# Output projection, second token half: scaling on ScalarE, sum on GpSimd, mean by a ScalarE pass

## What was changed

For T 4 to 7, ScalarE multiplies the whole row tile x by ALPHA in place (four passes, ahead of its first `z_rstd`). VectorE does only the product with gate1; GpSimd adds it to x. The accumulator of `z_tile` falls away for these tiles, so the row sum is taken by one more ScalarE pass for each T (`z_sum`), and `z_mean` waits for it. The lists of ScalarE and VectorE around the switch are reordered. The two product buffers are now also guarded against GpSimd's reads. The first half (T 0 to 3) is as before.

```diff
--- before.py
+++ after.py
@@ -349,6 +349,8 @@
     o_out = [sig("o_out%d" % i) for i in range(2)]
 
     p_const = sig("p_const")
+    p_z1 = sig("p_z1")
+    a_zs = sig("a_zs")
 
     pe_unit = sig("pe_unit")
     pe_tr = sig("pe_tr")
@@ -421,6 +423,11 @@
         s_ = v_ev if on_dve(name) else a_ev
         return s_, s_.at(*name)
 
+    def z_ready(nb, T):
+
+        s_ = v_z1 if T < 4 else p_z1
+        return s_, s_.at("z", nb, T)
+
 
     def pool_prog(g):
         p_const.inc(g.memset(epst[:], EPS), "eps")
@@ -493,6 +500,13 @@
         def load_g(gr):
             after(*(("G", gr - 2, 15) if gr >= 2 else ("J", 15, 1)))
             load(w8_in[gr % 2], slot8[gr % 2], w_in, C_G + gr, "g", gr)
+
+        def z_add(nb, T):
+            n_ = WO.index((nb, T))
+            g.wait_ge(v_z1.h, v_z1.at("m", nb, T))
+            g.wait_ge(a_zs.h, a_zs.at("x", T))
+            cols = slice(nb * 512, (nb + 1) * 512)
+            p_z1.inc(g.tensor_tensor(out=x1[T][:, cols], in0=x1[T][:, cols], in1=ztmp[n_ % 2][:], op=ALU.add), "z", nb, T)
 
         def load_wo(nb, i, *event):
             load(w16_in[i], slot16[i], w_o, nb, *event)
@@ -565,9 +579,14 @@
         load_wo(2, 0, "wo", 2)
         after("wo", 0, 3)
         load_wo(3, 1, "wo", 3)
+        for T in range(4, 8):
+            z_add(1, T)
         after("wo", 1, 7)
         load_wo(0, 2, "wo", 0, "again")
         for j2 in range(22):
+            if j2 < 3:
+                for T in range(4, 8):
+                    z_add((2, 3, 0)[j2], T)
             if j2 == 4:
                 load_ada(20)
             load_f1(j2)
@@ -1657,6 +1676,11 @@
             r_out(7, p)
 
 
+        def z_sum(T):
+            a.wait_ge(p_z1.h, p_z1.at("z", 0, T))
+            a_zs.inc(act(jrow[:], x1[T], AF.Identity, accum_out=smt[T][:, 4:5]), T)
+            a.wait_ge(a_zs.h, a_zs.at(T))
+
         def z_rstd(T):
             a.wait_ge(v_mu.h, v_mu.at("z", T))
             a_ss.inc(act(jrow[:], x1[T], AF.Square, bias=smt[T][:, 5:6], accum_out=sdt[T][:, 0:1]), "z", T)
@@ -1680,9 +1704,12 @@
             if n_ >= 2:
                 a.wait_ge(v_act.h, v_act.at(*F1[n_ - 2]))
             else:
-                a.wait_ge(v_z1.h, v_z1.at("z", 0, 7))
+                a.wait_ge(p_z1.h, p_z1.at("z", 0, 7))
             a_sg.inc(act(sgb[n_ % 2][:], ps[2 * ((n_ + 1) % 2)], AF.Silu), j, th_)
 
+        for T in range(4, 8):
+            a.wait_ge(x1_in[T].h, x1_in[T].at("x"))
+            a_zs.inc(act(x1[T], x1[T], AF.Identity, scale=ALPHA), "x", T)
         z_rstd(0)
         z_rstd(1)
         x1_rstd(0)
@@ -1693,11 +1720,15 @@
         h2_copy(0)
         x1_rstd(3)
         h2_copy(1)
+        h2_copy(2)
+        z_sum(4)
+        z_sum(5)
+        h2_copy(3)
         z_rstd(4)
-        h2_copy(2)
+        z_sum(6)
         z_rstd(5)
+        z_sum(7)
         z_rstd(6)
-        h2_copy(3)
         z_rstd(7)
         x1_rstd(4)
         tables_silu()
@@ -2088,16 +2119,24 @@
             v.wait_ge(pe_unit.h, pe_unit.at("wo", nb, T))
             if n_ == 0:
                 v.wait_ge(g1_in.h, g1_in.at("row"))
+            if n_ >= 18:
+                sem, count = z_ready(*WO[n_ - 2])
+                v.wait_ge(sem.h, count)
             v_z1.inc(v.tensor_tensor(out=ztmp[n_ % 2][:], in0=ps[WO_BANK[nb, T]], in1=g1bc[:, cols], op=ALU.mult), "m", nb, T)
+            if T >= 4:
+                return
             v.wait_ge(x1_in[T].h, x1_in[T].at("x"))
             v.wait_ge(v_z1.h, v_z1.at("m", nb, T))
             v_z1.inc(v.scalar_tensor_tensor(out=x1[T][:, cols], in0=x1[T][:, cols], scalar=ALPHA, in1=ztmp[n_ % 2][:], op0=ALU.mult, op1=ALU.add,
                                             accum_out=smt[T][:, nb:nb + 1]), "z", nb, T)
 
         def z_mean(T):
-            v.wait_ge(v_z1.h, v_z1.at("z", 3 if T < 4 else 0, T))
-            v_mu.inc(v.tensor_reduce(out=smt[T][:, 4:5], in_=smt[T][:, 0:4], axis=AX.X, op=ALU.add), "zs", T)
-            v.wait_ge(v_mu.h, v_mu.at("zs", T))
+            if T < 4:
+                v.wait_ge(v_z1.h, v_z1.at("z", 3, T))
+                v_mu.inc(v.tensor_reduce(out=smt[T][:, 4:5], in_=smt[T][:, 0:4], axis=AX.X, op=ALU.add), "zs", T)
+                v.wait_ge(v_mu.h, v_mu.at("zs", T))
+            else:
+                v.wait_ge(a_zs.h, a_zs.at(T))
             v_mu.inc(v.tensor_scalar(out=smt[T][:, 5:6], in0=smt[T][:, 4:5], scalar1=-1.0 / D, scalar2=None, op0=ALU.mult), "z", T)
 
         def x1_a(T):
@@ -2206,17 +2245,17 @@
         z_tile(3, 7)
         h2_d(2)
         z_tile(0, 4)
-        z_mean(4)
         h2_c(3)
         z_tile(0, 5)
-        z_mean(5)
         h2_d(3)
         z_tile(0, 6)
+        z_mean(4)
+        z_tile(0, 7)
+        z_mean(5)
+        x1_a(4)
         z_mean(6)
-        x1_a(4)
-        z_tile(0, 7)
+        x1_b(4)
         z_mean(7)
-        x1_b(4)
         x1_a(5)
         x1_b(5)
         h2_c(4)
```

## What the kernel has to compute

```python
mix = _token_mixer(h, w_in, ...)          # ends in: concat([o_a, o_b]) @ w_o
x = _layernorm(ALPHA * x + gate1 * mix, ln1_g, ln1_b)
h = _layernorm(x) * (1.0 + scale2) + shift2
x = _layernorm(ALPHA * x + gate2 * _swiglu(h, w_ffn_in, w_ffn_out), ln2_g, ln2_b)
```

## Baseline

| | us |
|---|---|
| median of 3 runs | 1999.67 (1995.66 to 2000.0) |
| the profiled execution, its own time | 1996.43 |
| its span on the slowest core | 1994.9 (all cores 1989.6 to 1994.9) |
| PE busy | 1813.0 (91%) |
| DVE busy | 849.1 (43%) |
| ACT busy | 606.2 (30%) |
| POOL busy | 170.8 (9%) |

### Profiler output for the unedited kernel

How to read it: one execution, slowest core, us unless ns; L and a number is a source line. 1 busy time by engine, 2 the same in 40 slices (tenths; PEclk the granted TensorE clock), 3 DMA queues, 4 the chain that set the end, 5 groups by cost and what they waited for, 6 DMA issues and landing times.

```text
span 1994.9 us, 32869 instructions; the slowest of 8 cores (1989.6 to 1994.9 us)
## 1 busy us (share of the span) xinstructions
PE 1813.0 (91%) x12185; PEld 974.4 (49%) x12356; DVE 849.1 (43%) x1431; ACT 606.2 (30%) x1264; POOL 170.8 (9%) x330
## 2 busy tenths in 40 slices
PE   0148999999999999998998999999999999999997
PEld 0135666465656555664444444444444444444443
DVE  2036664687888836665698100000000100023068
ACT  2036461566666646663247100000000000000000
POOL 2100000101010011001010110110000001000000
PEclk9999999999999999998998999999999999999999
DMA  9999443475846286658795596664543455775566
GB/s 196 170 209 229 99 90 84 70 133 85 154 65 109 44 131 103 107 86 192 231 178 139 82 148 108 104 108 85 106 72 67 73 85 105 157 160 115 118 195 206
DMA packets 67420, 249.40 MB, mean 125 GB/s; under 512 B 8032, under 2 KB 8512, under 8 KB 61888
## 3 DMA queue, kind: packets, MB, share of 16 engines
q0 software_dynamic: 46080, 167.79, 51.5%
q1 hardware_dynamic: 21184, 79.50, 12.3%
HBM read 391.91 MB, written 23.12 MB: 208 GB/s over the span
## 4 chain that ended last, share of the span: by engine, by line
PE 77%; DMA 9%; DVE 6%; issue 4%; ACT 3%; POOL 0%; DVEq 0%; SPq 0%; ACTq 0%; POOLq 0%
PE pp_S L1234 15%; PE pp_ps L1234 15%; PE pp_ps L778 10%; PE pp_ps L774 9%; DMA sb_slot<-w_ada 5%; PE pp_S L1249 4%; PE pp_H L1249 4%; PE pp_ps L1249 3%; PE pp_S L774 2%; PE pp_H L956 2%; PE pp_S L778 2%; PE pp_S L940 2%; PE pp_ps L1145 2%; DMA sb_xb<-xs 1%; PE pp_S L1145 1%
## 5 line engine op out<-in xcount | busy, mean ns | idle before, releaser
L1234 PE MATMUL pp_S<-sb_h2T,sb_half 128*128 128x512 bf16 x1378 | 310.6, 380 | 8.2 <-ACT sb_h2T L1293 6.6
L1234 PE MATMUL pp_ps<-sb_h2T,sb_half 128*128 128x512 bf16 x1376 | 309.0, 379 | 1.7
L774 PE MATMUL pp_ps<-sb_hT,sb_half 128*128 128x512 bf16 x1061 | 248.9, 385 | 9.7 <-DVE sb_hT L1753 5.2
L1234 PEld LDWEIGHTS pp_S<-sb_h2T,sb_half 128*128 128x128 bf16 x1408 | 137.3, 98 | 171.5 <-issue 8.9
L1234 PEld LDWEIGHTS pp_ps<-sb_h2T,sb_half 128*128 128x128 bf16 x1408 | 136.9, 98 | 163.9
L774 PEld LDWEIGHTS pp_ps<-sb_hT,sb_half 128*128 128x128 bf16 x1104 | 105.4, 99 | 123.5 <-issue 14.6
L778 PE MATMUL pp_ps<-sb_half,sb_hT 128*128 128x256 bf16 x1344 | 161.1, 274 | 0.0
L2139 DVE TENSOR_TENSOR sb_actT<-sb_sgb,pp_S 128x512 bf16<-128x512 f32 x44 | 30.2, 687 | 261.4 <-PE pp_S L1234 248.2
L2139 DVE TENSOR_TENSOR sb_actT<-sb_sgb,pp_ps 128x512 bf16<-128x512 f32 x44 | 30.2, 687 | 261.4 <-PE pp_ps L1234 255.2
L778 PEld LDWEIGHTS pp_ps<-sb_half,sb_hT 128*128 128x128 bf16 x1344 | 129.1, 98 | 14.9
L1249 PE MATMUL pp_S<-sb_ringE,sb_actT 128*128 128x512 bf16 x520 | 129.0, 379 | 0.6
(11 more groups left out here) (209 smaller groups left out, 2256.2 us busy)
## 6 DMA issues: line engine op xcount, KB each, us to landing
sb_half<-w_f POOLq DMA_DIRECT2D x88, 512.0 KB, 12.1
sb_slot<-w_ada POOLq DMA_DIRECT2D x64, 512.0 KB, 16.5
sb_half<-w_in POOLq DMA_DIRECT2D x64, 512.0 KB, 15.2
sb_ringE<-w_f POOLq DMA_DIRECT2D x44, 512.0 KB, 7.8
sb_xb<-xs SPq DMA_DIRECT2D x16, 1024.0 KB, 18.4
sb_slot<-w_o POOLq DMA_DIRECT2D x20, 512.0 KB, 12.7
sb_adaR<-w_adam POOLq DMA_DIRECT2D x16, 512.0 KB, 9.5
sb_x1p<-xs SPq DMA_DIRECT2D x8, 1024.0 KB, 16.9
```

The costliest lines, as they stand in the source:

```text
L774: mm = pe.matmul(bank, w[:, kc, c0:c0 + 128], hT[tg][:, kc, :], start=kc == 0, stop=kc == 15)
L1234: mm = pe.matmul(ps[b_ + part], slot8[2 * i + part][:, kc, c0:c0 + 128], h2T[:, kc, th_ * 512:(th_ + 1) * 512], start=kc == 0, stop=kc == 15)
```

## On the chip

Run time stayed within half a per cent, up by 0.25%.

The changed kernel takes 2005.17 us (median of nine executions) against 1999.67 us. The ratio is 1.0025, with a 95% interval of 1.0015 to 1.0035: slower by 0.25%, about 5 us.

The account below looks back on a forecast made before the run. TensorE was taken to bound the kernel; 5 us won at the switch were lost before the third feed-forward unit, and last transposes up to 1 us late, summing to -0.7 to +1 us: 1999.5 us, range 1994 to 2005.5.

Parts of the forecast that it names:

- No more than about 10 us is in play: At TensorE's switch to the feed-forward product: waits of 3.81 and 4.86 us limit what is in play to 10 us (0.5%).
- VectorE then follows TensorE unit by unit: Output projection's second half: 16 sums of 0.69 us leave VectorE, 11 us and a little more, so it keeps pace.
- the fourth row is ready before it is asked for: At the switch: the fourth h2 row should be ready before TensorE asks, and the 3.81 us wait goes.
- the feed-forward starts 5 us earlier: At the switch: the feed-forward product could start at about 1050.7 instead of 1056.08 us.
- VectorE can catch up with the 8 us: ScalarE's four scalings of 2 us delay its first square by 8 us, which VectorE can catch up.
- The new tiles' squares already run back to back on ScalarE: Squares of tokens 4 to 7 on ScalarE: already back to back at a step of 2.68 us.
- the sum passes among them put the first Silu at 1069.1 us: ScalarE after the switch: four sum passes of about 2.2 us; first Silu at about 1069.1 instead of 1062.37 us.
- the 5 us won at the switch are lost again in front of the third unit: Third feed-forward unit: starts at 1070.7 instead of 1071.36 us, so the 5 us won earlier are lost again.
- The rival: GpSimd and VectorE slow each other, ScalarE still pays 9 us: about 2005 us; strongest slower case, slower overall given 0.25.

## Looking back

### Why the prediction was wrong, and what the cause is

The cause of the 0.25%: VectorE was meant to be relieved, and was not, while the work put behind it still had to be paid. Times with a plus sign are counted from one fixed TensorE instruction just before output unit (2, 3), as medians over the eight cores; the first half's last row is called the fourth tile here, the first of the new ones the fifth.

VectorE lost the sixteen sums, but it got two delays for them. First, GpSimd's adds and VectorE's two-input passes hold each other up: ten VectorE passes of 2.35 us took 27.9 us together instead of 23.5. Second, ScalarE's four scalings of x, 7.3 us, stand ahead of its first square, so VectorE's first LayerNorm pass started 4.1 us later. Against about 8 us of relief stand 8.5 us of delay, and the x1 row of the fourth tile was finished at +61.7 us instead of +61.1. Everything after that hangs on a chain of store, add, sum pass, copy, square, second store and product, in which the fifth tile's first pass now stands behind the fourth tile's copy. It came at +86.3 instead of +81.3, and TensorE waited 3.9 to 5.9 us in front of the third feed-forward unit. The 5.0 us that the seventh unit is late add up so: 0.6 us at the fourth tile's x1, 3.3 us between it and the third unit (44.0 us instead of 40.7), and 1.1 us from the third unit to the seventh.

The shown part is this: with the adds cut to 16 columns the kernel took 1.0001 times the time of the kernel before, with only the scalings cut to 16 columns 0.9999 times, and with only the sum passes cut 1.0018 times. Removing either of the two delays of VectorE is enough to undo the loss; removing the sum passes, which look the most costly in ScalarE's row, is not.

Point by point:

- **No more than about 10 us is in play, at two waits of TensorE (3.81 and 4.86 us).** This bounds a gain, and no kernel measured here was faster than the one before beyond its interval. It left out that a new wait can arise, and one did.
- **VectorE then follows TensorE unit by unit, the fourth row is ready before it is asked for, and the feed-forward starts 5 us earlier.** This is the step that failed. The feed-forward started 1.7 us earlier, and TensorE still waited 1.80 us for the row in the slowest core. The step took 0.69 us sums away and left all other VectorE instructions at their old length, so it put the blocking at nothing; 2.35 us passes took 2.75 us, one 4.11 us, 4.4 us in all. With the adds cut to 16 columns, and scalings and sum passes in place, the kernel did what was forecast: the start came at +80.5 us (forecast, counted the same way, +81.1), the third unit at +101.8 (forecast +101.1), and the total was 1.0001 times the old one.
- **VectorE can catch up with the 8 us by which ScalarE's first square is late.** The square was 7.1 us late and VectorE's first pass 4.1 us, since it had 3 us to spare. It did not catch up on these 4.1 us: with the adds cut, the fourth tile's x1 was finished at +57.2 us, and the terms without this delay give about +53.1 (an estimate: 61.1 less the 8 us of relief). The forecast start was reached even so, which means that this delay alone did no harm; together with the blocking it did, for without the scalings the start came at +80.6 instead of +84.6.
- **The new tiles' squares already run back to back on ScalarE; the sum passes among them put the first Silu at 1069.1 us, and the 5 us won at the switch are lost again in front of the third unit.** In the kernel before only the last square and the pass behind it ran back to back; ScalarE was idle 1.72 and 1.60 us ahead of the second and third square. In the new kernel the passes did follow one another, and the length of the row was well sized: the first Silu was forecast at +99.5 and came at +99.1 with the adds cut. In the changed kernel it came at +103.1, as the second sum pass waited 2.74 us for GpSimd's add and the copy stood behind it. The loss in front of the third unit was rightly foreseen. What was missed is a second, equally late end: VectorE's first product stands behind a pass that waits for the store of the fifth tile's x1, 11 to 12 us, as it did in the kernel before. With the sum passes cut, the Silu came 5 us earlier and the product only 1.3 us. With the product moved ahead of that pass as well, the third unit came 4.4 us earlier (+99.9 against +104.3), but TensorE then waited for the next rows, and the seventh unit won only 0.9 us.
- **The rival: GpSimd and VectorE slow each other down, so that VectorE gains nothing while ScalarE still pays 9 us of sums, which gives about 2005 us.** Its first half is what happened: VectorE gained nothing. That its number met the 2005.17 us so closely is in part luck, since it does not have the scalings' 4.1 us, and the sum passes were worth 1.4 us at the third unit and 0.9 us at the seventh. It had been given a chance of one in four together with every other way to be slower. The prediction had no row of GpSimd's arithmetic beside VectorE, as the kernel before has none, and so no reason to hold the old lengths for certain.
- **Terms left out.** Behind the longer wait in front of the third unit the granted clock was 0.81 during it in the slowest core, about 1.6 us. The reload of output weights was issued 9 us later behind GpSimd's adds, and TensorE waited up to 2.3 us for it.

What stays open: the share of the new order on ScalarE. The fifth tile's square stands behind the copy of the fourth row now, and in every changed kernel measured the fifth tile's first pass came 3.9 to 4.1 us behind that copy's start; before it came 2.7 us ahead of it. With both sum passes and scalings cut to 16 columns, the feed-forward started 7.5 us earlier than in the kernel before, yet the third unit only 1.6 us earlier and the seventh 0.2 us later: the third unit started 23.7 us after that copy, and before 17.8 us after it. So a relief of VectorE larger than the forecast one did not make the kernel faster either. The order alone was not undone, so this part is read from the traces and not shown by a run. Of the 3.3 us lost between the fourth tile's x1 and the third unit, 1.4 us went away with the sum passes; how the rest divides among the order, the adds at the switch and a second store that was 1.1 us longer is not known. No run cut adds and scalings together.

### What to carry to other kernels

Work moved from VectorE to GpSimd is not gone from VectorE when both read two operands from SBUF at the same time: count what is left of each as a wait of the other, and do it before asking what the freed time is worth. A ScalarE pass put "where it is idle" costs what the first instruction behind it is worth to the engine that waits for it, here 4.1 of 7.3 us. When the path goes through a store and back, find what stands in line behind the wait for the store; an instruction with no need of it (here the first product) hides how late the others are.

### What the runs showed of the hardware

- A GpSimd fp32 add of 128 x 512 took 1.26 us when it met no VectorE pass, and 3.18 us in the median beside VectorE's two-input passes; one of 128 x 16 took 0.21 us and 2.13 us. The page "GPSIMD Engine Reference" of the Trainium skill, section "Engine selection", puts a two-input elementwise operation on GpSimd at about twice VectorE's time; 1.26 us against the 0.69 us of the sum that VectorE had before, which scaled x as well, is 1.8 times, so the trace agrees.
- The harm was unequal. In the slowest core ten of the sixteen adds took 1.9 to 2.1 us longer, and six of the ten VectorE passes 0.4 us longer, one 1.8 us. VectorE's product with a PSUM input kept its 0.69 us.
- A VectorE pass that met an add in progress waited out a second add too, which began 0.66 us after the pass: 4.11 us instead of 2.35.
- A store of 1 MB of x1 took 10 to 12 us from the pass that finished it to the pass that waited for it (medians over the cores, 11.5 and 10.0 us before, 11.6 and 11.1 after), four to five VectorE passes long.
